# Low halves of the second FFN on VectorE, GpSimd held at the norms, and two staging places that join five units sooner

**Profiler page.** One profiled execution on the slowest core, in us unless ns is written; L12 is line 12 of the kernel. 1 busy time (PEld: TensorE's weight loads), 2 busy tenths in 40 slices (PEclk: granted clock), 3 DMA queues, 4 the chain that ended last, 5 costly groups with the idle time before them and its releaser, 6 DMA issues.

```text
span 699.3 us, 10885 instructions; the slowest of 8 cores (689.3 to 699.3 us)
## 1 busy us (share of the span) xinstructions
PE 672.8 (96%) x3416; PEld 547.8 (78%) x3416; DVE 461.2 (66%) x597; ACT 355.7 (51%) x517; POOL 171.4 (25%) x116
## 2 busy tenths in 40 slices
PE   7999999999999999999999999999998888999995
PEld 5687878888787778887677988999977667788884
DVE  4530377773731387767974778776775866988994
ACT  4641376545441466547433566544435674666660
POOL 0046530000245500003104000000028543444340
PEclk9999999999999999999999999999999997888887
DMA  8960379823540331248566996786636877999940
GB/s 254 284 201 31 122 125 149 214 95 121 154 148 30 121 121 61 91 150 257 186 201 175 263 300 214 246 254 212 190 90 174 230 232 208 311 343 330 322 171 30
DMA packets 35735, 129.54 MB, mean 185 GB/s; under 512 B 4080, under 2 KB 4288, under 8 KB 35680
## 3 DMA queue, kind: packets, MB, share of 16 engines
q1 hardware_dynamic: 32256, 116.73, 52.7%
q0 software_dynamic: 3008, 11.62, 9.2%
q10 hardware_dynamic: 416, 0.50, 0.3%
HBM read 124.50 MB, written 4.33 MB: 184 GB/s over the span
## 4 chain that ended last, share of the span: by engine, by line
PE 82%; DVE 7%; issue 4%; ACT 3%; DMA 2%; POOL 1%; DVEq 0%; SPq 0%; ACTq 0%; POOLq 0%
PE bank L579 16%; PE bank L580 15%; PE bank L581 15%; PE bank L1402 8%; PE bank L1505 5%; PE bank L1506 4%; PE bank L1507 4%; PE bank L1403 4%; DVE WL L550 3%; DMA raw<-in_weights 2%; PE bank L656 2%; PE bank L797 2%; ACT WH L541 1%; POOL WL L560 1%; PE bank L801 1%
## 5 line engine op out<-in xcount | busy, mean ns | idle before, releaser
L550 DVE TENSOR_TENSOR WL<-raw,WH 128x1024 fp32r<-128x1024 f32 x136 | 175.5, 1337 | 65.3 <-ACT WH L541 65.0
L541 ACT ACTIVATE WH<-raw 128x1024 fp32r<-128x1024 f32 x157 | 156.4, 1049 | 13.0 <-DMA raw<-in_weights 12.3
L579 PE MATMUL bank<-WH,XB 128*128 128x512 f32 (+1 forms) x264 | 110.6, 419 | 4.6 <-DVE WL L550 4.6
L580 PE MATMUL bank<-WL,XB 128*128 128x512 f32 (+1 forms) x264 | 107.8, 408 | 0.0
L581 PE MATMUL bank<-WH,XB 128*128 128x512 f32 (+1 forms) x264 | 107.7, 408 | 0.0
L579 PE MATMUL bank<-WH,XRH 128*128 128x512 f32 x224 | 90.3, 403 | 0.6 <-DVE WL L550 0.6
L550 DVE TENSOR_TENSOR XRL<-raw,XRH 128x1024 fp32r<-128x1024 f32 x28 | 35.8, 1285 | 80.8 <-ACT XRH L541 80.8
L580 PE MATMUL bank<-WL,XRH 128*128 128x512 f32 x224 | 88.8, 397 | 0.0
L581 PE MATMUL bank<-WH,XRL 128*128 128x512 f32 x224 | 88.8, 396 | 0.0
L1402 PE MATMUL bank<-XB,WH 128*128 128x416 f32 x288 | 87.3, 368 | 0.0
L1403 PE MATMUL bank<-XB,WL 128*128 128x208 f32 x288 | 74.3, 258 | 0.0
(11 more groups left out here) (225 smaller groups left out, 1079.3 us busy)
## 6 DMA issues: line engine op xcount, KB each, us to landing
raw<-in_weights SPq DMA_DIRECT2D x157, 512.0 KB, 6.2
raw<-in_hist SPq DMA_DIRECT2D x28, 512.0 KB, 4.7
bias_raw<-in_weights SPq DMA_DIRECT2D x15, 512.0 KB, 14.6
out_raw<-in_weights SPq DMA_DIRECT2D x8, 512.0 KB, 15.2
bias_scratch<-AO POOLq DMA_DIRECT2D x1, 3712.0 KB, 41.2
R<-in_weights SPq DMA_DIRECT2D x6, 512.0 KB, 13.5
side_raw<-in_weights SPq DMA_DIRECT2D x6, 512.0 KB, 13.7
gainB<-in_ln_gain POOLq DMA_DIRECT2D x4, 512.0 KB, 5.9
```

What stands on the lines that cost most here:

```text
L541: nc.scalar.activation(hi, raw_of(u), ACT.Copy).then_inc(hi_done, 1)
L550: nc.vector.tensor_tensor(lo, raw_of(u), hi.bitcast(F32), ALU.subtract)\
L579: nc.tensor.matmul(to, sh, wh, start=one, stop=False)
L580: nc.tensor.matmul(to, sh, wl, start=False, stop=False)
```

**Timings so far.**

| what | value |
|---|---|
| time, median of 3 runs | 702.05 us (701.22 to 767.81) |
| the profiled execution's own time | 702.16 us |
| its span, slowest core (core 5) | 699.3 us, granted clock 0.963 |
| core 6, the shortest | 689.3 us, granted clock 0.996 |
| TensorE, VectorE, ScalarE, GpSimd busy | 96%, 66%, 51%, 25% |
| chain of waits that ended last | PE 82%, DVE 7%, issue 4%, ACT 3%, DMA 2%, POOL 1% |
| VectorE low halves from `raw` (L550) | 136 of them, 175.5 us |
| GpSimd low halves from `raw` (L560) | 21 of them, 55.8 us, mean 2666 ns |
| longest waits of TensorE after 480 us | 3.0 us for VectorE's `R` L1335; 0.7 us for GpSimd's `WL` L560 |

**Computes.**

```
mix = hgrn2_mixer(h, ...)  or  swa_sink_mixer(h, ..., k_sh, v_sh, sinks, w_out, bias...)
h = layer_norm(ALPHA * h + mix, ln_gain[layer, 0], ln_bias[layer, 0])
gate, up = split(h @ w_ffn_in[layer])
h = layer_norm(ALPHA * h + (silu(gate) * up) @ w_ffn_out[layer], ln_gain[layer, 1], ln_bias[layer, 1])
```

**Patch.** The second FFN's low halves all go to VectorE; attention's stay on GpSimd. GpSimd waits after its power in four norms until both scaled halves of the norm are done (`rows_ready`). The two places `RAW_SIDE` (the second tile of `R` and `side_raw`) join the ring of staging places at unit `("ob", 0, 1)` instead of `("ob", 1, 2)`, and their first load waits for the side tile's norm instead of the `keys` product. The order in VectorE's and ScalarE's programs is written out, nearly as it was.

```diff
-RAW_STAGES = [..., (UNIT_NO[("ob", 1, 2)], RAW_SIDE),
+RAW_STAGES = [..., (UNIT_NO[("ob", 0, 1)], RAW_SIDE),
...
+POOL_SECOND = [0, 0, 0, 0, 0, 0, 0, 0, 0, 0, 0, 0, 0, 0, 0, 0]
+POOL_ATTENTION = [1, 1, 1, 1, 1, 1, 1, 1, 1, 1, 1, 1]
...
     if u[0] in ("kv", "ob"):
-        return True
+        return POOL_ATTENTION[u[1] if u[0] == "kv" else 4 + u[1] + 2 * u[2]] > 0
...
     n = WEIGHT_NO[u] - WEIGHT_NO[("in", 1, 0, 0)]
-    return n in (1, 2, 6) or n >= 12 and n % 4 == 3
+    return n < len(POOL_SECOND) and POOL_SECOND[n] > 0
...
                 elif place >= RAW_FROM[2]:
-                    sp.wait_ge(gemm, DONE[("keys", 1)])
+                    sp.wait_ge(n_lo[1][1], 2)
...
             else:
-                norm_stats(dve, norm, 0)
-                norm_rows(dve, norm, 0)
-                norm_split_vector(dve, norm, 0, ACC[0])
+                norm_half(dve, 2, 0, 0)
+                norm_half(dve, 2, 0, 1)
+                norm_total(dve, 2, 0)
+                norm_rows(dve, 2, 0)
+                norm_split_half(dve, 2, 0, ACC[0], 0)
+                norm_split_half(dve, 2, 0, ACC[0], 1)
                 split_lo(dve, ("norm", 2))
...
+            def rows_ready(pool, i, t):
+                pool.wait_ge(n_y[i][t], 2)
...
             norm_gpsimd(pool, 0, 1)
+            rows_ready(pool, 0, 1)
...
                             norm_gpsimd(pool, 1, 0)
+                            rows_ready(pool, 1, 0)
...
             norm_gpsimd(pool, 1, 1)
+            rows_ready(pool, 1, 1)
             split_pool(pool, ("queries", 1))
...
             norm_gpsimd(pool, 2, 0)
+            rows_ready(pool, 2, 0)
             split_pool(pool, ("norm", 2))
```

More of the change, by code:

```diff
@@ L239 @@
 FREE_AT.update({u: LAST_USE[BEFORE[u]] if u in BEFORE else 0 for u in UNITS if u[0] == "x"})
-RAW_STAGES = [(0, RAW), (UNIT_NO[WEIGHTS[N_MIXER]], RAW_EXTRA), (UNIT_NO[("ob", 1, 2)], RAW_SIDE),
+RAW_STAGES = [(0, RAW), (UNIT_NO[WEIGHTS[N_MIXER]], RAW_EXTRA), (UNIT_NO[("ob", 0, 1)], RAW_SIDE),
               (UNIT_NO[("in", 1, 1, 0)], RAW_BIAS), (UNIT_NO[("in", 1, 3, 0)], RAW_OUT)]
@@ L1603, in ffn_scalar @@
                 split_hi(act, ("ob", 1, BATCHES - 1))
[L1604 to L1607, removed]
+                silu(0)
+                split_hi(act, ("in", 1, 0, 0))
+                hidden(0)
+                split_hi(act, ("turn", 1, 1, 0))
+                silu(1)
+                split_hi(act, ("in", 1, 1, 0))
+                hidden(1)
+                split_hi(act, ("turn", 1, 2, 0))
+                silu(2)
+                split_hi(act, ("in", 1, 2, 0))
+                for s, (j, t) in enumerate(steps[3:], 3):
+                    hidden(s - 1)
+                    split_hi(act, ("turn", layer, j, t))
                     silu(s)
@@ L1669, in ffn_vector @@
             else:
-                norm_stats(dve, norm, 0)
-                norm_rows(dve, norm, 0)
-                norm_split_vector(dve, norm, 0, ACC[0])
-                split_lo(dve, ("norm", 2))
[L1674 to L1677, removed]
+                norm_half(dve, 2, 0, 0)
[4 more added lines that the diff above has]
+                norm_split_half(dve, 2, 0, ACC[0], 1)
+                split_lo(dve, ("norm", 2))
+                product_of(0)
+                split_lo(dve, ("ob", 1, BATCHES - 1))
+                split_lo(dve, ("in", 1, 0, 0))
+                hidden(0)
+                split_lo(dve, ("turn", 1, 1, 0))
+                product_of(1)
+                split_lo(dve, ("in", 1, 1, 0))
+                hidden(1)
+                split_lo(dve, ("turn", 1, 2, 0))
+                product_of(2)
+                split_lo(dve, ("in", 1, 2, 0))
+                for s, (j, t) in enumerate(steps[3:], 3):
+                    hidden(s - 1)
+                    split_lo(dve, ("turn", layer, j, t))
                     product_of(s)
-                    if s == 0:
-                        split_lo(dve, ("ob", 1, BATCHES - 1))
                     split_lo(dve, ("in", layer, j, t))
@@ L1986, in attn_vector @@
             norm_split_vector(dve, 1, 1, ACC[1])
+            split_lo(dve, ("qb", 1, 0))
             dve.wait_ge(a_sk, 1)
@@ L1997, in attn_vector @@
             attended(0)
+            split_lo(dve, ("batch", 0))
             logits(2)
             attended(1)
+            split_lo(dve, ("batch", 1))
             logits(3)
@@ L2040, in bias_by_key, with rows_second @@
                 pool.dma_start(far[:, :], A["far"]).then_inc(a_bf, 16)
+            def rows_ready(pool, i, t):
+                pool.wait_ge(n_y[i][t], 2)
+            def rows_second():
+                rows_used(2)
+                rows(3)
             def ffn_splits(layer):
@@ L2045, in ffn_splits @@
                     rows(1)
[L2046 to L2052, removed]
                 if layer == 0:
@@ L2080, in later_gpsimd @@
             rows(2)
[L2081 to L2086, removed]
+            split_pool(pool, ("queries", 2))
+            split_pool(pool, ("qb", 1, 0))
+            split_pool(pool, ("batch", 0))
+            split_pool(pool, ("batch", 1))
+            split_pool(pool, ("batch", 2))
+            split_pool(pool, ("batch", 3))
+            split_pool(pool, ("ob", 1, 0))
+            split_pool(pool, ("ob", 1, 1))
+            split_pool(pool, ("ob", 1, 2))
             norm_gpsimd(pool, 2, 0)
+            rows_ready(pool, 2, 0)
             split_pool(pool, ("norm", 2))
             split_pool(pool, ("ob", 1, BATCHES - 1))
-            ffn_splits(1)
+            split_pool(pool, ("in", 1, 0, 0))
+            split_pool(pool, ("turn", 1, 1, 0))
+            rows_second()
+            split_pool(pool, ("in", 1, 1, 0))
+            split_pool(pool, ("turn", 1, 2, 0))
+            split_pool(pool, ("in", 1, 2, 0))
+            for j in range(3, FG):
+                split_pool(pool, ("turn", 1, j, 0))
+                split_pool(pool, ("in", 1, j, 0))
             norm_gpsimd(pool, 3, 0)
```

**Predicted.** It took TensorE at a granted clock of 0.81 to bound the second FFN, with the norm ahead on the path; 3.7 + 0.8 - 0.7 = 3.8 us off 702.05 gave 698.2 us, range 694 to 702.5.

**Outcome.** Faster: a run takes 0.69% less time than it did.

The changed kernel takes 697.14 us (median of 4 runs, 696.78 to 697.75) against 701.88 us before: a ratio of 0.9931, with a 95% interval of 0.9918 to 0.9943. Measured again beside the experiments it took 696.42 us against 702.68 us, ratio 0.9908 (0.9890 to 0.9926). So the change takes off 5 to 6 us.

The account below looks back on a forecast made before the run.

Parts of the forecast that it names:

- likeliest case: Whole kernel: 698.2 us, with most of the gain from the norm behind attention; chance 0.94 for within 2%.
- The FFN: Second FFN: TensorE, busy 20.00 of 20 us at clock 0.81, gains only its pause, about 0.8 us.
- The norm: Norm behind attention: the hold gives back about 4 us, of which perhaps 3.7 us reach the FFN's first product.
- Attention: Attention: the hold puts GpSimd's low halves off by a microsecond or so, and TensorE waits; 0.7 us taken back.
- VectorE has room: Second FFN: with all low halves VectorE needs about 8.2 us a step, TensorE some 9.8 us, so VectorE carries it.
- path to a slower kernel: Second FFN: full DMA stretches VectorE's low halves, TensorE waits some 1.5 us in ten steps, 717 us; slower: chance 0.03.

**Why the prediction was right in its number and wrong in its reason.**

The prediction was 698.2 us with a range of 694 to 702.5; 697.14 us was measured. Its likeliest case was a small gain at an unchanged clock, nearly all of it from the norm behind attention. In fact about half of the gain or more is a clock that no longer falls. The number came close by luck: by stage medians the FFN gave 4.6 us more than was said, while the norm gave 0.5 us less, attention cost 1.2 us more, and the part ahead of attention, which was not priced, was 0.8 us longer.

**The main cause is the clock of TensorE in the second FFN.** There the chip granted most cores 0.81 of TensorE's 2.4 GHz: 232 of 264 core records of the kernel before, and 2 of 72 of the changed kernel. At median that FFN took 107.6 us on the cores of the kernel before at 0.81, and 102.2 us on those of the changed kernel at full clock. There the weights' DMA bounds it: on the slowest core ScalarE waited 9.2 us from 590 to 680 us for one group of its loads to land, and the DMA engines were at a share of 0.99 to 1.01 from 590 to 660 us. The time is that of the slowest core, so a single pair of cores at 0.81 gives the gain away: the one run of the changed kernel that had such a pair took 701.79 us, the four runs beside it 694.33 to 696.45 us. What the clock is worth, less the price of keeping it, is shown by the kernel before with nothing but a short added wait of TensorE early in the FFN: no core fell, and it took 699.40 us against 702.68 us. These are 3.3 us of the 6.3 us that the changed kernel gained on the same chip, where it took 696.42 us. Most of the other 3.0 us can be put to the norm, whose stage is 3.2 us shorter; no run separates it in the time of the kernel.

**The FFN: the step that failed.** It was said that TensorE bounds the FFN at a granted clock of 0.81 and gains only its pause, 0.8 us. That took the clock as a given of the kernel. It was not: at median the FFN went down by 5.4 us, seven times the term. A sign was in the profile before: core 6 ran the same program at a mean clock of 0.996 and was 10 us shorter than core 5. Where the clock stayed at 0.81 the term had the wrong sign too, since the changed kernel's FFN took 108.8 us there, 1.2 more than before.

**The norm: right, slightly too large.** 3.7 us were expected from GpSimd's silence beside VectorE's two scaled halves of the norm behind attention. The two halves went from 5.57 to 1.42 us, and the stage from the last attention product to the first FFN product from 10.3 to 7.2 us: 3.2 us by the unrounded medians. The reason was half right. It was put down to the hold (GpSimd waits until the scaled halves are done), but without the hold the stage is just as short, and it is as short with the low halves alone moved to VectorE; with them put back on GpSimd and the hold kept it is short as well. Either of the two is enough. The trace agrees here with the Trainium skill, "SBUF — State Buffer", section "Who interferes with whom", by which a VectorE instruction with two SBUF inputs contends with a GpSimd instruction that reads SBUF: VectorE's low half took 1223 ns with GpSimd still, and 1699 ns in the mean where GpSimd worked for 9.57 of 20 us.

**Attention: right in kind, too small.** 0.7 us were taken off for the hold, which starts GpSimd's low halves of attention later. TensorE's wait for one of them grew from 0.7 to 1.9 us. The wait itself costs 0.3 us at the stage's end (55.5 to 55.8 us), but on 10 of the 16 cores in the two profiled runs of the changed kernel the clock falls to 1.2 GHz behind it, and the stage takes 57.4 us: 1.9 us. Of two other kernels that keep the hold, 5 of 16 cores showed this; without the hold no core did.

**VectorE has room: right.** The path to a slower kernel was that a full DMA and not GpSimd stretched VectorE's low halves. They took 1223 ns at a DMA share of 1.00, so that path is shut. It was also priced too high: its own figures, 11.0 against 9.8 us a step, give a wait of 1.2 and not 1.5 us a step.

**What moved the clock.** No part of the change does it alone. With the FFN's low halves back on GpSimd 8 of 72 cores fell, without the hold 34 of 72, with the staging places as before 22 of 48, and with only the low halves moved 56 of 80. All four kernels took 700.57 to 700.66 us. The clearest test is the kernel before with one added wait of TensorE for up to about 2 us early in the FFN's first product: none of 40 cores fell, and it was faster by a ratio of 0.9954. In the profiled run of the kernel before TensorE had no wait in the first 11 us of the FFN, and six of eight cores fell 4 to 6 us into it. So a pause there is enough to prevent the fall; whether by itself or through the 1.2 GHz that followed it on three cores is not separated.

The other kernels fit this only in part. TensorE's wait early in the FFN and the cores that fell were: none, and 232 of 264 (before); 0.7 us two microseconds in, and 34 of 72, 22 of 48 and 56 of 80 (no hold, places as before, low halves alone); 1.4 us six microseconds in, and 8 of 72 (low halves back on GpSimd); 1.9 us three microseconds in, and 0 of 40 (the added wait). The changed kernel is the exception: its early wait is 0.7 us too, and 2 of 72 fell. Nor does its longer wait in attention (1.9 us) explain this, since the kernel with the staging places as before has both waits and often falls. So what keeps the clock in the changed kernel stays open, as does what its parts add to each other. Two more things are untested: the written-out order of VectorE's and ScalarE's programs was put back in no run, and the kernels with one part changed ran on another chip than the changed kernel's second measurement. The kernel before fell about as often on both chips, 172 of 200 and 60 of 64.

The level is 13/16, 0.8125 in the records, and it sets in 4 to 12 us behind the FFN's first product. The Trainium skill, "TensorE: Matmul & The Clock Gate", Part 1, names a peak-current limiter with that level, which takes a whole die down once three of its cores run dense matmuls. The level agrees; the whole die does not, since cores 0 and 1, 2 and 3, 4 and 5, 6 and 7 fell together and often without the other pair of their die, and from 440 to 500 us TensorE was busy for 60.00 of 60 us on all eight cores of the kernel before, at 1.00 on each.

**What to carry to other kernels.**

Look at the granted clock of every core and every run before you price a stage: if cores of one program differ in it, the clock is not a constant of the stage, a change of the schedule can move it, and the slowest core decides. Where the DMA bounds a stage at full clock, try a short pause of TensorE at its start: here 1.9 us of waiting took 3.3 us off. Keep GpSimd's reads of SBUF away from VectorE's two-input instructions on a norm's path, but check what the held GpSimd work feeds: here the hold was not needed once GpSimd had nothing to do beside the norm, and cost up to 1.9 us elsewhere.

**What the runs showed of the hardware.**

- The 0.81 clock comes in pairs of neighbouring cores: no pair was ever split. Of 156 pairs counted over the five kernels of the experiments that showed it 61 fell, and of 132 of the kernel before 116, each time both cores.
- Once granted, 0.81 lasts to the last product of the FFN, over 100 us (1.2 GHz can come in between). TensorE is then busy without a pause, 20.00 of 20 us.
- A wait can speed a kernel up: 1.9 us added at one place, 3.3 us less in all (702.68 to 699.40 us).
- Dense work of all eight cores does not always bring it: at 440 to 500 us TensorE was busy without a pause on all of them at a granted clock of 1.00.
- A wait of 1.9 us in place of 0.7 us went with a fall of the clock to 1.2 GHz on 10 of the 16 cores in the two profiled runs of the changed kernel, and a stage 1.6 us longer there.
